# Low rank attention: probabilities divided by their sums ahead of the transposes, values as the stationary operand

**Profile.** How to read it: one execution, slowest core, us unless ns; L and a number is a source line. 1 busy time by engine, 2 the same in 40 slices (tenths; PEclk the granted TensorE clock), 3 DMA queues, 4 the chain that set the end, 5 groups by cost and what they waited for, 6 DMA issues and landing times.

```text
span 1099.2 us, 14127 instructions
## 1 busy us (share of the span) xinstructions
PE 1092.9 (99%) x5851; PEld 928.4 (84%) x5851; DVE 621.1 (56%) x690; ACT 585.9 (53%) x919; POOL 139.5 (13%) x203
## 2 busy tenths in 40 slices
PE   9999999999999999999999999999999999999998
PEld 6877888888999988888889888888889888888887
DVE  5544554467555545556668665555457866555442
ACT  6888744444555434347567364444447846444431
POOL 1031311110232100122320010000004400000000
PEclk9999999999999999999999999999999999999999
DMA  8833534444654555534141255554544245555451
GB/s 329 315 148 117 189 115 154 153 183 162 243 189 157 196 192 188 194 128 186 61 154 54 100 192 185 179 178 168 190 153 141 110 153 204 182 188 192 172 182 68
DMA packets 29232, 185.40 MB, mean 169 GB/s; under 512 B 3552, under 2 KB 3936, under 8 KB 9184
## 3 DMA queue, kind: packets, MB, share of 16 engines
q1 hardware_dynamic: 27344, 178.31, 44.9%
q0 software_dynamic: 1680, 5.92, 1.5%
q10 hardware_dynamic: 144, 0.26, 0.1%
HBM read 183.43 MB, written 1.05 MB: 168 GB/s over the span
## 4 chain that ended last, share of the span: by engine, by line
PE 96%; ACT 2%; DMA 1%; DVE 1%; issue 0%; SPq 0%
PE ps L590 24%; PE ps L592 24%; PE ps L593 24%; PE ps L570 6%; PE ps L724 3%; PE ps L705 3%; PE ps L642 3%; PE ps L643 3%; PE ps L641 3%; PE ps L945 1%; ACT t L1233 1%; DMA t<-in_w 1%; ACT t L1236 1%; PE ps L694 1%; PE ps L786 0%; DVE t L1989 0%
## 5 line engine op out<-in xcount | busy, mean ns | idle before, releaser
L1836 DVE TENSOR_TENSOR t<-t 128x2048 fp32r<-128x2048 f32 (+7 forms) x290 | 414.8, 1445 | 341.0 <-ACT t L1236 338.6
L1236 ACT ACTIVATE t<-t 128x2048 fp32r<-128x2048 f32 (+7 forms) x258 | 338.7, 1336 | 278.9 <-PE ps L593 236.0
L590 PE MATMUL ps<-t 128*128 128x512 f32 (+2 forms) x1178 | 465.1, 395 | 0.5 <-ACT t L1236 0.5
L593 PE MATMUL ps<-t 128*128 128x512 f32 (+2 forms) x1178 | 457.4, 388 | 0.0
L592 PE MATMUL ps<-t 128*128 128x512 f32 (+2 forms) x1178 | 457.1, 388 | 0.2 <-DVE t L1836 0.2
L593 PEld LDWEIGHTS ps<-t 128*128 128x128 f32 x1178 | 221.1, 188 | 45.5
L590 PEld LDWEIGHTS ps<-t 128*128 128x128 f32 x1178 | 221.4, 188 | 43.4 <-ACT t L1236 1.1
L592 PEld LDWEIGHTS ps<-t 128*128 128x128 f32 x1178 | 221.5, 188 | 43.1 <-DVE t L1836 0.9
L2519 POOL TENSOR_TENSOR t<-t 128x32 f32<-128x32 f32 (+8 forms) x108 | 92.6, 868 | 504.1 <-ACT t L1233 447.9
L1233 ACT ACTIVATE t<-ps,t 128x256 f32<-128x256 f32 (+4 forms) x216 | 96.3, 456 | 85.5 <-DVE t L1989 39.8
L1236 ACT ACTIVATE t<-ps 128x512 fp32r<-128x512 f32 (+7 forms) x97 | 52.4, 557 | 74.5 <-PE ps L570 72.9
(11 more groups left out here) (109 smaller groups left out, 543.8 us busy)
## 6 DMA issues: line engine op xcount, KB each, us to landing
t<-in_w SPq DMA_DIRECT2D x155, 1024.0 KB, 4.9
t<-in_w SPq DMA_DIRECT2D x12, 512.0 KB, 4.5
t<-in_w SPq DMA_DIRECT2D x5, 768.0 KB, 4.1
t<-in_g POOLq DMA_DIRECT2D x4, 512.0 KB, 8.8
t<-in_w SPq DMA_DIRECT2D x2, 640.0 KB, 3.8
t<-in_w SPq DMA_DIRECT2D x4, 256.0 KB, 4.6
t<-in_x SPq DMA_DIRECT2D x1, 1024.0 KB, 7.6
t<-in_memt POOLq DMA_DIRECT2D x1, 1024.0 KB, 8.0
```

The lines of the kernel that those rows point to most:

```text
L590: e.matmul(o, sh, wh, start=k0 + j == 0, stop=False)
L593: t = e.matmul(o, sl, wh, start=False, stop=last and j == n - 1)
L1236: return e.activation(o, src, ACT.Copy, scale=scale)
L1836: return e.tensor_tensor(o, a, b, op)
```

**Timings so far.**

| what | value |
|---|---|
| time, median of 3 runs | 1101.03 us (1101.0 to 1101.23) |
| profiled execution: its time, its span | 1101.06 us, 1099.2 us |
| granted TensorE clock | 1.0 |
| TensorE matmuls (PE) | 1092.9 us busy, 99% of the span |
| VectorE (DVE) | 621.1 us busy, 56% |
| ScalarE (ACT) | 585.9 us busy, 53% |
| GpSimd (POOL) | 139.5 us busy, 13% |
| chain that ended last | PE 96%, ACT 2%, DMA 1%, DVE 1% |

**Task.**

```python
def mla_mixer(h, k, v, w_q_a, q_a_norm, w_q_b, q_norm, w_out, cos, sin):
    B, T, _ = h.shape                     # 1, 256; 8 heads, key width 128 + 64, value width 128
    q = (rms_norm(h @ w_q_a, q_a_norm) @ w_q_b).reshape(B, T, MLA_HEADS, QK_NOPE + QK_ROPE)
    q = rms_norm(q, q_norm)
    q = jnp.concatenate([q[..., :QK_NOPE], apply_rope(q[..., QK_NOPE:], cos, sin)], axis=-1)
    scale = (QK_NOPE + QK_ROPE) ** -0.5
    kpos = jnp.arange(T)

    def block(s0):                        # 128 positions at a time
        t = s0 + jnp.arange(Q_BLOCK)
        qb = lax.dynamic_slice_in_dim(q, s0, Q_BLOCK, axis=1)
        s = jnp.einsum('bqhd,bkhd->bhqk', qb, k).astype(jnp.float32) * scale
        p = masked_softmax(s, kpos[None, :] <= t[:, None])
        o = jnp.einsum('bhqk,bkhd->bqhd', p.astype(v.dtype), v)
        return o.reshape(B, Q_BLOCK, MLA_HEADS * MLA_V)
...
    return o @ w_out

def second_block(x, ...):
...
            x = x + mla_mixer(rms_norm(x, b_attn_norm[j]), shared_k, shared_v, ...)
        x = x + swiglu(rms_norm(x, ffn_norm[layer]), ffn_w_gate_up[layer], ffn_w_down[layer])
```

**Modification.** For the low rank attention, VectorE multiplies each unit's probabilities by the reciprocals of their sums (`normalise`), in place and ahead of their transposes. The products with the values swap their operands: the values are stationary and the transposed probabilities move (`weigh_turned`), so that the output of a group comes out with its columns on the partitions, as the product with `w_out` takes it. It is split straight from the accumulation bank; `turn_out_2`, its four transposes per group, and the division of the output go. The splits move to other places in the loop, and the transposes of unit 0 go to bank 1. Attentions of the other kinds keep `weigh` and `divide`.

```diff
--- before.py
+++ after.py
@@ -465,6 +465,7 @@
 NSA, NSA_GROUPS = nsa_units()
 LAST_OF_FIRST = max(u.i for u in NSA if u.block == 0)
 MLA, MLA_GROUPS = mla_units()
+NORMED = ('mla',)
 S_BANKS = {"fox": lambda i: (6, 7)[i % 2], "nsa": lambda i: (6, 7)[i % 2], "mla": lambda i: (6, 7)[i % 2]}
 O_BANKS = {"fox": (2, 3), "nsa": (2, 3, 2, 3, 2, 3, 0, 1, 2, 2, 2, 2), "mla": (2, 3)}
 
@@ -706,10 +707,13 @@
                 first = False
         t.then_inc(*summed(("on", "s", u.of, u.i)))
 
-    def turn_rows(u, P):
-        w.wait_ge(*after("off", "s", u.of, u.i))
+    def turn_rows(u, P, k=None):
+        if u.of in NORMED:
+            w.wait_ge(*after("normed", u.of, u.i))
+        else:
+            w.wait_ge(*after("off", "s", u.of, u.i))
         p = P[u.i % len(P)]
-        turn(("P", u.of, u.i), [p[:, a * u.keys + c:a * u.keys + c + deep(u)] for a in range(u.rows) for c in range(0, u.keys, 128)])
+        turn(("P", u.of, u.i), [p[:, a * u.keys + c:a * u.keys + c + deep(u)] for a in range(u.rows) for c in range(0, u.keys, 128)], k)
 
     def weigh(u, PT, groups):
 
@@ -724,6 +728,23 @@
                 t = e.matmul(bank[k][:, o:o + v.shape[1]], PT[u.i % len(PT)][0:rows, z * 128:(z + 1) * 128], v,
                              start=c == 0, stop=c == len(blocks) - 1)
                 z += 1
+        t.then_inc(*summed(("weighed", u.of, u.i), *[("on", "o", *g) for g in u.ends]))
+
+    def weigh_turned(u, PT, groups):
+
+        (g,), banks = groups_of(u), O_BANKS[u.of]
+        k, nkb, per = banks[groups.index(g) % len(banks)], u.keys // 128, 2 if u.kind == "fox" else 1
+        if u.opens:
+            take(k, "o", *g)
+        w.wait_ge(*after("off", "P", u.of, u.i))
+        values = values_of(m, u)
+        for a in range(0, u.rows, per):
+            at = values[a][1] // 128 * 128
+            for b in range(nkb):
+                for c in range(per):
+                    o = bank[k][64 * c:64 * c + 128 // per, at:at + 128]
+                    z = (a + c) * nkb + b
+                    t = e.matmul(o, values[a + c][2][b][1], PT[u.i % len(PT)][:, z * 128:(z + 1) * 128], start=b == 0, stop=b == nkb - 1)
         t.then_inc(*summed(("weighed", u.of, u.i), *[("on", "o", *g) for g in u.ends]))
 
 
@@ -1171,23 +1192,19 @@
     def mla_values(u):
         for h in range(u.h + 1):
             w.wait_ge(*after("off", "kvb", 2 + u.block, h))
-        weigh(u, m.PT2, MLA_GROUPS)
-
-    def turn_out_2(c, h):
-        w.wait_ge(*after("off", "o", "mla", h, c))
-        turn4(("mo", c, h), m.stg2[:, h, col4(c)])
+        weigh_turned(u, m.PT2, MLA_GROUPS)
 
     def out_2(k, h):
         return pieces(m.low)(k, h) if k < 4 else pieces(m.HT)(k, h)
 
     def ready(k, h):
-        return after("off", "mo", k // 4, h)
+        return after("off", "o", "mla", h, k // 4)
 
     for i in range(9):
         if i < 6:
             mla_scores(MLA[i])
         if 2 <= i < 8:
-            turn_rows(MLA[i - 2], m.P2)
+            turn_rows(MLA[i - 2], m.P2, 1 if i == 2 else None)
         if i == 1:
             gemm(136, low_k, ready_k, (1,))
         elif i == 6:
@@ -1203,12 +1220,9 @@
             turn_keys_2(1, 1, 4)
             turn_query_2(1, 1, 0)
             turn_rope_keys(1, 5)
-        elif i in (4, 6, 8):
-            turn_out_2(*{4: (0, 0), 6: (0, 1), 8: (1, 0)}[i])
         if i == 8:
             gemm(137, out_2, ready, (1,))
     gemm(138, out_2, ready, (1,))
-    turn_out_2(1, 1)
     gemm(139, out_2, ready, (0,))
     gemm(140, out_2, ready, (0,))
     turn_half("f2", 0, 0)
@@ -1797,8 +1811,8 @@
             place(("qn", i // 2, 1), m.qn[:, 4:8, half(i // 2)], m.cst("gqq"))
             if i == 0:
                 place(("kn", 0, 1), m.kn[:, 4:8, half(0)], m.cst("gkk"))
-        elif i == 5:
-            split(("mo", 0, 0), m.low[0][:, 0:4, half(0)])
+        elif i == 4:
+            split(("o", "mla", 0, 0), m.low[0][:, 0:4, half(0)])
         if 2 <= i < 8 and i % 3 == 1:
             copy_rows(MLA[i - 2], m.PT2)
         if i < 6:
@@ -1807,14 +1821,14 @@
         if i == 1:
             raw_heads("kvb", 3, 1, m.vv[:, 1, 512:1024], m.cols("ss", "kva", 1), 0)
         elif i == 6:
-            split(("mo", 0, 1), m.low[0][:, 0:4, half(1)])
-        elif i == 8:
-            split(("mo", 1, 0), m.HT[0][:, 4:8, half(0)])
+            split(("o", "mla", 1, 0), m.low[0][:, 0:4, half(1)])
+        elif i == 7:
+            split(("o", "mla", 0, 1), m.HT[0][:, 4:8, half(0)])
         if 2 <= i < 8:
             for j in range(2):
                 cut(137 + (i - 2) // 2, (i - 2) % 2 * 2 + j)
+    split(("o", "mla", 1, 1), m.HT[0][:, 4:8, half(1)])
     cut_by_piece(140)
-    split(("mo", 1, 1), m.HT[0][:, 4:8, half(1)])
     cut_by_piece(141)
     split_half("f2", 0, 0)
     split_half("f2", 1, 0)
@@ -2000,6 +2014,16 @@
         rows, n = deep(u), -(-u.keys // 128) * u.rows * 128
         e.tensor_copy(PT[u.i % len(PT)][0:rows, 0:n], bank("P", u.of, u.i)[0:rows, 0:n]).then_inc(
             *out(("off", "P", u.of, u.i)))
+
+    def normalise(u, P):
+
+        n0 = u.n[0] % 4 if u.kind == "mla" else u.n[0]
+        f, sums = m.cols("over", u.kind, u.block, u.h, u.n[0], n=u.rows), m.cols("sum", groups_of(u)[0])[:, n0:n0 + u.rows]
+        w.wait_ge(*after("off", "s", u.of, u.i))
+        e.reciprocal(f, sums).then_inc(*out(("over", u.of, u.i)))
+        w.wait_ge(*after("over", u.of, u.i))
+        p = heads(P[u.i % len(P)][:, 0:u.rows * u.keys], u.keys)
+        tt(p, p, bc(f, u.keys), ALU.mult).then_inc(*out(("normed", u.of, u.i)))
 
     def divide(g, n, d, dst, gates=None):
 
@@ -2462,8 +2486,8 @@
             p = bank("kn", 1, 1).rearrange("p (k t) -> p k t", t=128)
             e.tensor_scalar(m.kn[:, 4:8, half(1)], p, m.cst("gkk"), None, ALU.mult).then_inc(*out(("off", "kn", 1, 1)))
             place_rope(1)
-        elif i == 5:
-            split(("mo", 0, 0), both(m.low, 0, 4, 0))
+        if i >= 5 and i < 7:
+            normalise(MLA[i - 1], m.P2)
         if i < 6:
             u = MLA[i]
             w.wait_ge(*after("scale q", u.block))
@@ -2471,21 +2495,21 @@
         if i == 1:
             for h in range(2):
                 head_sums("qb", 2, h, 4)
+        if 1 <= i < 5:
+            normalise(MLA[i - 1], m.P2)
+        if i == 4:
+            split(("o", "mla", 0, 0), both(m.low, 0, 4, 0))
         if 2 <= i < 8 and i % 3 != 1:
             copy_rows(MLA[i - 2], m.PT2)
-        if i >= 3:
-            for g in MLA[i - 3].ends:
-                w.wait_ge(*after("on", "kn", g[1], 1))
-                divide(g, 4, 128, m.stg2[:, g[1], col4(g[2])])
         if i == 6:
-            split(("mo", 0, 1), both(m.low, 0, 4, 1))
-        elif i == 8:
-            split(("mo", 1, 0), both(m.HT, 4, 8, 0))
+            split(("o", "mla", 1, 0), both(m.low, 0, 4, 1))
+        elif i == 7:
+            split(("o", "mla", 0, 1), both(m.HT, 4, 8, 0))
         if i >= 3:
             for j in range(2):
                 cut(137 + (i - 3) // 2, (i - 3) % 2 * 2 + j)
+    split(("o", "mla", 1, 1), both(m.HT, 4, 8, 1))
     cut_by_piece(140)
-    split(("mo", 1, 1), both(m.HT, 4, 8, 1))
     for b in range(2):
         add_and_gain_half("mwo", b, 0, "f2", G_FF1, ("kr", 1))
     cut_by_piece(141)
```

**Outcome.** The edit hardly moved the run time (-0.14%).

| what | before | after |
|---|---|---|
| time, median of 20 runs each | 1101.43 us | 1099.57 us |
| ratio after to before | | 0.9986, 95% interval 0.998 to 0.9992 |
| profiled execution: its time, its span | 1101.06 us, 1099.2 us | 1100.23 us, 1098.4 us |
| PE busy, matmuls | 1092.9 us, x5851 | 1091.7 us, x5835 |
| DVE busy | 621.1 us | 622.2 us |

By the ratio the kernel is about 1.5 us faster (0.0014 of 1101.43 us; the interval goes from 0.9 to 2.2 us), by the medians 1.86 us, and both lie within 0.2%. Sixteen matmuls are gone, the four transposes of each of four output groups.

A forecast was written before the change was run, and what follows sets the result against it. The prediction took TensorE to bound the kernel: 1101.0 us less 1.6 us of transposes plus 1.3 us of new waits gave 1100.7 us, between 1099.3 and 1102.7 us.

The forecast's parts named there:

- The bound: Whole kernel, this loop included: TensorE's matmuls follow without gaps, so whatever it stops issuing comes off the end unless new waits replace it.
- The transposes: Four output groups in the loop: TensorE sheds their transposes, 0.44 or 0.39 us per group, about 1.6 us saved.
- The operands: Products with the values in the loop: they keep their number and shape.
- The new waits: TensorE in the loop: divisions ahead of the probabilities' transposes delay VectorE's work, returning about 1.3 us of the 1.6 us.
- Early in the loop: Loop's early part: divisions push back VectorE's maxima, copies and rope placement, so TensorE slips by some 0.4 us.
- At unit 4: Unit 4's transposes, the tightest place: VectorE's division ends near 883.2 us, after their 882.08 us start, costing about 1 us.
- way to the other side: All six units: each waits its division's length, 5.4 us less 1.6 us saved, 1104.8 us; slower by over 0.2%: chance 0.11.
- the class: Whole kernel's time against before: within 0.2%, chance 0.82.

**Why the prediction was right, and where its sum was off.**

The main cause, outright: TensorE bounds this kernel, and it no longer issues the sixteen transposes of the attention's output. The stretch of the loop, from its first mask product to the first transposes of the feed-forward's input, took 41.68 us before and 39.94 us after. With these transposes alone put back into the changed kernel it took 41.41 us. So 1.47 us of the 1.74 us gained go with them, and the gain reaches the end of the kernel: 1099.57 us after 1101.43 us, 1.5 us by the ratio of 0.9986 and 1.86 us by the medians.

**The bound.** The forecast took TensorE as the limit and nothing as won except what it stops issuing. That held: it is busy for 99% of both spans. Its matmuls did not follow each other quite without a wait, though. In the kernel before they took 0.11 and 0.22 us too long at two places of the loop, which the busy time, with its modelled ends, does not show; both are taken up below.

**The transposes, forecast at 1.6 us.** By the differences of starts between the two traces the four groups took 0.44, 0.45, 0.43 and 0.53 us, 1.85 us together. The forecast had read 0.44 us from the first group, and 0.39 us from a row that is no output group but the transposes of unit 4's probabilities. For the last group it also matters that behind transposes the second weight product, too, starts late, 0.31 us after the first instead of 0.23 us. That is a part of the difference; 0.08 us of the last group stay unexplained.

**The operands.** The forecast kept the products with the values at their price, and eight of them take 0.89 us in both kernels.

**The new waits, forecast to give back 1.3 us: this term of the sum was mis-sized.** Measured against the kernel before, the waits and small changes of TensorE's pace in the loop add up to about +0.1 us (-1.74 us in all, against -1.85 us from the transposes). With all six divisions left out of the changed kernel, the stretch took 39.48 us: the divisions cost 0.46 us, not 1.3 us, and the rest of the change takes waits of the old order away. There are three parts to it.
- Early in the loop 0.4 us of slip were expected, since VectorE does its other work later, the placement of the rope keys among it. The weight load behind that placement waited for 0.16 us, and TensorE came out of these scores only some 0.03 us late. The products of unit 0 took 0.10 us more, and not without the divisions.
- At unit 4, 1 us was expected. The count put the end of its division near 883.2 us in the clock of the trace before. It ended at 882.79 us in the clock after, in which the whole loop stands 0.89 us later, so at 881.9 us in the same clock: 1.3 us earlier than counted. Two things are in it. First, the forecast had everything ahead of this division a little later than in the kernel before, and it was not: the maxima of unit 4 started 0.03 us later. Three divisions had come in ahead of them, 2.4 us, but one output division of 0.81 us had left, and two idle stretches of VectorE, 0.45 and 1.02 us in the kernel before, took most of the rest. Second, VectorE goes from one item to the next faster than durations say. A multiply has a duration of 0.69 us but the next instruction starts 0.60 us after its start, and a whole division takes 0.81 us, not 0.9 us. From unit 3's division to the end of unit 4's it took 3.5 us (879.29 to 882.79 us), where the durations that the forecast used sum to 3.9 us. So about 0.4 us of the 1.3 us is spacing, and the rest, an estimate, is lateness that never came. For the duration, the Trainium skill's page "VectorE: DVE Perf Modes", in the section on the TRN2 errata, has (N + 151) / 0.96 ns for an fp32 `tensor_tensor` add, 691 ns at 512 columns; the multiply here, at 0.69 us, agrees with it. In the end the weight load of unit 4's transposes waited for 0.31 us, and the transposes started 0.18 us later against the products ahead of them than in the kernel before, where they had already come about 0.1 us late.
- The forecast did not count a wait that the change removes. In the kernel before, VectorE cut the weights of chunk 138 late, since a split ahead of the cuts waited for the divided and transposed output; TensorE lost 0.22 us there (3.08 us for the chunk's first half, 2.86 us after). With sixteen transposes put back whose result nobody waits for, it stayed at 2.82 us, so it is the waiting for them and not their presence that made the cuts late.

**Why they cost so little.** Not because VectorE had much time to spare at this place, but because its idle time was just long enough for what came in. In 18.99 us of the loop it was idle for 3.95 us before and for 0.53 us after. A second multiply per division, 0.6 us each, stretched the loop by 3.02 us at once, and the kernel took 1101.91 us. With the same work in another order, each division behind the copies, splits and cuts of its step, TensorE stood for 1.89 us at unit 4 and the kernel took 1103.08 us. On the same chip the kernel before took 1100.45 us; the ratios to it are 1.0008 (0.9999 to 1.0017) and 1.0016 (1.0007 to 1.0026). The forecast's way to the other side was that the waits for the divisions add up from step to step, to 1104.8 us. In the change as it is they did not, since VectorE's idle time took them up; with that idle time gone, as with the second multiply, every further multiply ahead of unit 4's transposes was waited for. Of the loss by the other order a part is a lower clock of TensorE behind the wait, about 1.6 us where it came.

**The outcome.** 1100.7 us was forecast, within 0.2% of before, in a range of 1099.3 to 1102.7 us; 1099.57 us came. The range and the class held. The gain was forecast at 0.3 us and was 1.5 us or more, so that the class held is owed in part to its width, 2.2 us to either side. The point was 1.1 us too high: the waits account for 1.2 us and the transposes for 0.25 us, both to the same side, and the median of the kernel before, 0.4 us above the one forecast from, goes the other way.

**What to carry to other kernels.**

Where one engine bounds the whole kernel, count the instructions it no longer issues by the distance between starts, including what the neighbours' starts gain. Work moved to an engine in front of it is free only up to that engine's idle time in the same stretch, which can be summed from the trace by start-to-start spacing, not by durations; look also for waits of the old order that go with the change. Put the moved piece ahead of work that can wait, and not behind it: behind it, the same divisions made TensorE stand for 1.89 us instead of waiting for about 0.3 us.

**What the runs showed of the hardware.**

A stand of TensorE can cost more than its own length. With the divisions moved to the end of their steps TensorE stood for 1.89 us, and over the 3.6 us that followed the granted clock was 0.55, so for most of it the lower of the two levels, 1.2 GHz instead of 2.4 GHz; matmuls of 512 columns started every 0.42 us instead of every 0.23 us, and 1.58 us were lost. From 888.70 to 893.80 us it was 0.98. In the profiled execution of the kernel with the second multiply, TensorE stood for 1.66 us, and the clock stayed at 1.00. By the mean clocks it does not come in every execution: of the ten of the kernel with the divisions last, six have a mean clock of 0.998 and take 1102.85 to 1104.19 us, and four have 1.0 and take 1101.12 to 1102.51 us. A mean clock of 0.998 also stands in one of twenty executions of the kernel after, the longest one with 1102.19 us. The Trainium skill's page "TensorE: Matmul & The Clock Gate", in its section on what is actually happening, tells of a clock gate that is set by how busy the engine has been recently, with the throttled state as the default; the fall after a stand and the return after dense matmuls agree with it. What exactly decides between the two outcomes was not tried.

A VectorE multiply of 128 x 512 lasts 0.69 us, and yet the next instruction starts 0.60 to 0.61 us after its start, as in the back-to-back rows from 879.49 to 882.71 us of the kernel after.
